# First loads in halves on two queues, seven token blocks per x tile in the opening loop, column sums ahead of the last x tile

### What is the reference?

```python
h = rms_norm(x, g_mix); proj = h @ w_in           # x: 1 x 1024 x 1024, float32
q, k, v of 8 stick-breaking heads and of 8 forgetting heads, forget logits, gates  <- proj
# stick-breaking, 8 heads, strictly causal
log_fail = where(strict, log_sigmoid(-z), 0)
after = cumsum(log_fail, reverse) - log_fail
w = where(strict, exp(log_sigmoid(z) + after), 0);  y_sb = w @ v
# forgetting attention, 8 heads: softmax(q.k/sqrt(d) + cumulated log forget) @ v, with q and k normed
x = x + (gateA * (y_sb @ w_o_sb) + gateB * (y_fx @ w_o_fox)) @ w_out
h = rms_norm(x, g_ffn); u = causal_conv3(h @ w_up); x = x + (silu(u1) * u2) @ w_down
```

### What does the change do?

SyncE first loads the eight columns of gains and the first half of the first weight tile, waits for that half, and then loads the next x tile, the second weight half and the rest of the small columns. The first x tile is loaded in two halves from ScalarE's queue. ScalarE and VectorE split the first tiles in halves. The opening loop covers seven token blocks for each x tile, the first tile in a group of four and a group of three; the column sums stand ahead of the last x tile. In the first six stick-breaking heads ScalarE makes max(z, 0) in a buffer of its own, and the scan adds it, in place of VectorE's pass of maximum and sum. The first key product group of the next pair no longer stands ahead of the values product of a pair's second head. The declarations of semaphores, and a rewritten condition on GpSimd that selects the same instructions in another form, are left out here.

```diff
...
 UNITS = 2 * (H + 1)
 SB_HALO, FX_HALO = H, 2 * H + 1
 HALO_AT = 72
+RELU_HEADS = H - 2
 DOWN_LAG, TAIL_LEAD = 4, 8
...
 ITEMS += [("w", w) for w in range(4, NW)]
 ITEM_OF_W = {n: i for i, (kind, n) in enumerate(ITEMS) if kind == "w"}
 ITEM_OF_X = {n: i for i, (kind, n) in enumerate(ITEMS) if kind == "x"}
+FIRST_X, FIRST_W = ITEM_OF_X[0], ITEM_OF_W[0]
 
 
 def whole(w):
...
                     sp.wait_ge(score_free, SB_HALO + H)
                 kind, n = ITEMS[i]
                 sp.dma_start(raw[RAW[i]], xt[n] if kind == "x" else wall[n]).then_inc(raw_in[RAW[i]], 16)
-            sp.dma_start(cols[:], cols_in).then_inc(cols_sem, 16)
-            for i in range(3):
+            first = raw[RAW[FIRST_W]]
+            sp.dma_start(cols[:, 0:KT], cols_in[:, 0:KT]).then_inc(gain_in, 16)
+            sp.dma_start(first[:, 0:HALF], wall[0][:, 0:HALF]).then_inc(first_w_in, 16)
+            sp.wait_ge(first_w_in, 16)
+            load(FIRST_W + 1)
+            sp.dma_start(first[:, HALF:W], wall[0][:, HALF:W]).then_inc(raw_in[RAW[FIRST_W]], 16)
+            sp.dma_start(cols[:, KT:NCOLS], cols_in[:, KT:NCOLS]).then_inc(cols_sem, 16)
+            for i in range(FIRST_W + 2, RAWS):
                 load(i)
             sp.dma_start(mats[:], mats_in[:, 0:2, :]).then_inc(mats_sem, 16)
             sp.dma_start(stage_t[:, 0:2 * P].rearrange("p (a b) -> p a b", a=2), mats_in[:, 2:4, :]).then_inc(masks_sem, 16)
             sp.dma_start(hmask[:], hmask_in).then_inc(masks_sem, 16)
             sp.dma_start(o_t[0:H, 0:S], pad_in).then_inc(pad_sem, 16)
-            for i in range(3, len(ITEMS)):
+            for i in range(RAWS, len(ITEMS)):
                 if i == ITEM_OF_W[WIDX["k", 2]]:
 
                     sp.wait_ge(f_dve, 3)
...
             pe.wait_ge(ones_set, 1)
             for n in range(WARM):
                 pe.matmul(pv[:, 0:P], ones[:], ones[:], start=True, stop=True)
-            pe.wait_ge(w_high, 2)
-            for part in range(3):
-                if part == 1:
-                    pe.wait_ge(*low_done(ITEM_OF_X[0]))
-                elif part == 2:
-                    split_ready(pe, 0)
-                for t in range(6):
-                    pe.matmul(v_bank[t], xhl[:, 0, part % 2, t * P:(t + 1) * P], parts(0)[part // 2][:, 0:HALF], start=part == 0, stop=False)
+            pe.wait_ge(first_x_high, 1)
+            pe.wait_ge(first_w_high, 1)
+            for ts, last in ((range(4), False), (range(4, TB - 1), True)):
+                for part in range(3):
+                    if last:
+                        pe.wait_ge(*low_done(FIRST_X))
+                    elif part == 1:
+                        pe.wait_ge(first_x_low, 1)
+                    elif part == 2:
+                        pe.wait_ge(first_w_low, 1)
+                    for t in ts:
+                        pe.matmul(v_bank[t], xhl[:, 0, part % 2, t * P:(t + 1) * P], parts(0)[part // 2][:, 0:HALF], start=part == 0, stop=False)
             for kt in range(1, KT):
+                if kt == KT - 1:
+
+                    pe.wait_ge(sq_added, KT - 1)
+                    for t in range(TB):
+                        mm = pe.matmul(pv[:, t:t + 1], prob_buf[2][:, t * P:(t + 1) * P], ones[:, 0:1], start=True, stop=True)
+                    mm.then_inc(col_summed, 1)
                 pe.wait_ge(*low_done(ITEM_OF_X[kt]))
                 split_ready(pe, kt // 2)
-                for t in range(6):
+                for t in range(TB - 1):
                     mm = v_sb(t, [kt])
                     if kt == KT - 1:
                         mm.then_inc(v_done, 1)
-
-            pe.wait_ge(sq_added, KT - 1)
-            pe.wait_ge(ones_set, 1)
-            for t in range(TB):
-                mm = pe.matmul(pv[:, t:t + 1], prob_buf[2][:, t * P:(t + 1) * P], ones[:, 0:1], start=True, stop=True)
-            mm.then_inc(col_summed, 1)
-            v_sb(6, range(KT)).then_inc(v_done, 1)
 
             pe.wait_ge(wf_low, 1)
             pe.wait_ge(col_ln, 1)
...
 
                 if p == 0:
                     pe.wait_ge(v_low, TB)
-                if p < 2:
-                    if p:
-                        pe.wait_ge(q_scaled, Q_AT[FX, 0] + 1)
-                    keys(p, 0, range(KT))
                 else:
-                    keys(p, 0, range(1, KT))
+                    pe.wait_ge(q_scaled, Q_AT[FX, p - 1] + 1)
+                keys(p, 0, range(KT))
                 if p == 0:
                     pe.wait_ge(f_summed, 2)
...
                     score(u)
                     if p and not n:
                         score_halo(p - 1)
-                        pe.wait_ge(q_scaled, Q_AT[FX, p] + 1)
-                        keys(p + 1, 0, range(1))
                         values(b)
             score_halo(PAIRS - 1)
 
 
             a, b = heads_of(PAIRS - 1)
-            keys(PAIRS, 0, range(1, KT))
+            pe.wait_ge(q_scaled, 2 * PAIRS)
+            keys(PAIRS, 0, range(KT))
             pe.wait_ge(k_staged, 2 * PAIRS)
             keys(PAIRS, 1, range(6))
             turn(a)
...
                     act.wait_ge(raw_in[RAW[i]], 16 * RAW_FILLS[i])
                     kind, w = ITEMS[i]
                     t = raw[RAW[i]]
+                    part = slice(HALF if i in (FIRST_X, FIRST_W) else 0, W)
                     if kind == "x":
-                        act.activation(xhl[:, w, 0, :], t, ACT.Copy, scale=cols[:, CG_MIX + w:CG_MIX + w + 1]).then_inc(w_high, 1)
+                        act.activation(xhl[:, w, 0, part], t[:, part], ACT.Copy, scale=cols[:, CG_MIX + w:CG_MIX + w + 1]).then_inc(w_high, 1)
                     else:
 
                         if PREV[w] is not None:
                             act.wait_ge(w_used, PREV[w] + 1)
                         elif slot_of(w)[0] == "x":
                             act.wait_ge(w_used, WIDX["branch", 0])
-                        act.activation(parts(w)[0], t, ACT.Copy).then_inc(w_high, 1)
-                    if i and ITEMS[i - 1][0] == "x":
+                        act.activation(parts(w)[0][:, part], t[:, part], ACT.Copy).then_inc(w_high, 1)
+                    if i == FIRST_W + 1:
+                        square(FIRST_X)
+                    elif i > FIRST_W and ITEMS[i - 1][0] == "x":
                         square(i - 1)
                 high_at[0] = max(high_at[0], n)
...
                 rows = slice(0, 2 * H if a == SB_HALO else P)
                 act.wait_ge(expd, a + 1)
                 act.activation(prob(a)[rows, :], prob(a)[rows, :], ACT.Ln, bias=1.0).then_inc(lned, 1)
+                if a < RELU_HEADS:
+
+                    if a:
+                        act.wait_ge(scanned, a)
+                    else:
+                        act.wait_ge(f_dve, 2)
+                    act.activation(prob_buf[2], scores_of(a), ACT.Relu).then_inc(relued, 1)
 
             def sb_end(a):
                 rows = slice(0, 2 * H if a == SB_HALO else P)
...
                 act.activation(otmp_h[0:HD, :, :], pvh[HD:P, :, 0, :], ACT.Copy)
                 act.activation(otmp_h[HD:P, :, :], pvh[0:HD, :, 1, :], ACT.Copy).then_inc(h_half, 1)
 
+            first = raw[RAW[FIRST_X]]
+            act.dma_start(first[:, 0:HALF], xt[0][:, 0:HALF]).then_inc(first_x_in, 16)
+            act.dma_start(first[:, HALF:W], xt[0][:, HALF:W]).then_inc(raw_in[RAW[FIRST_X]], 16)
             act.preload_act_table_set("natural_log_exp_and_others")
+            act.wait_ge(gain_in, 16)
+            act.wait_ge(first_x_in, 16)
+            act.activation(xhl[:, 0, 0, 0:HALF], first[:, 0:HALF], ACT.Copy, scale=cols[:, CG_MIX:CG_MIX + 1]).then_inc(first_x_high, 1)
+            act.wait_ge(first_w_in, 16)
+            act.activation(parts(0)[0][:, 0:HALF], raw[RAW[FIRST_W]][:, 0:HALF], ACT.Copy).then_inc(first_w_high, 1)
+            high_to(FIRST_W + 2)
             act.wait_ge(cols_sem, 16)
             act.wait_ge(eps_set, 1)
-            high_to(2)
             act.activation(wf[:, :, 0:4, :], wf_full, ACT.Copy).then_inc(wf_high, 1)
             high_to(13)
             act.wait_ge(col_summed, 1)
...
                         continue
                     kind, w = ITEMS[i]
                     t = raw[RAW[i]]
+                    part = slice(HALF if i in (FIRST_X, FIRST_W) else 0, W)
                     dve.wait_ge(w_high, HIGH_COUNT[i])
                     if kind == "x":
-                        dve.scalar_tensor_tensor(out=xhl[:, w, 1, :], in0=t, scalar=cols[:, CG_MIX + w:CG_MIX + w + 1],
-                                                 in1=xhl[:, w, 0, :].bitcast(F32), op0=ALU.mult, op1=ALU.subtract).then_inc(low_v, 1)
+                        dve.scalar_tensor_tensor(out=xhl[:, w, 1, part], in0=t[:, part], scalar=cols[:, CG_MIX + w:CG_MIX + w + 1],
+                                                 in1=xhl[:, w, 0, part].bitcast(F32), op0=ALU.mult, op1=ALU.subtract).then_inc(low_v, 1)
                     else:
                         hi, lo = parts(w)
```

(25 more changed lines are left out.)

### What does the profiler show before the change?

One profiled execution on the slowest core, in us unless ns is written; L12 is line 12 of the kernel. 1 busy time (PEld: TensorE's weight loads), 2 busy tenths in 40 slices (PEclk: granted clock), 3 DMA queues, 4 the chain that ended last, 5 costly groups with the idle time before them and its releaser, 6 DMA issues.

```text
span 469.3 us, 7664 instructions; the slowest of 8 cores (463.8 to 469.3 us)
## 1 busy us (share of the span) xinstructions
PE 455.5 (97%) x2998; PEld 402.8 (86%) x2998; DVE 282.0 (60%) x503; ACT 240.6 (51%) x410; POOL 26.7 (6%) x31
## 2 busy tenths in 40 slices
PE   5999999999998999999999999999999999999996
PEld 5788769887886888899988888898999999999994
DVE  1691415798988694834257584772422667666675
ACT  2890435579687586623163644556034445445453
POOL 0100000220201053000000000000000000000000
PEclk9799999999999899999999999999999999999999
DMA  7883002061101122113005162465899999999991
GB/s 228 253 245 119 2 0 91 0 228 45 60 31 46 45 90 80 57 46 135 1 36 186 48 178 91 148 219 172 272 304 327 307 315 323 305 328 328 306 306 46
DMA packets 21763, 74.45 MB, mean 159 GB/s; under 512 B 2352, under 2 KB 3776, under 8 KB 21728
## 3 DMA queue, kind: packets, MB, share of 16 engines
q1 hardware_dynamic: 19360, 68.91, 45.5%
q10 hardware_dynamic: 2368, 5.06, 3.2%
HBM read 73.40 MB, written 0.56 MB: 158 GB/s over the span
## 4 chain that ended last, share of the span: by engine, by line
PE 81%; DVE 7%; ACT 4%; DMA 3%; POOL 2%; issue 1%; SPq 0%; DVEq 0%; ACTq 0%; POOLq 0%
PE project L424 15%; PE scores L424 15%; PE turn_and_values L848 5%; PE project L461 4%; PE project L463 4%; PE project L462 4%; PE project L429 3%; PE project L430 3%; PE project L431 3%; PE turn_and_values L549 3%; PE scores L429 2%; PE scores L431 2%; PE scores L430 2%; PE scores L535 2%; DVE prob L1348 2%; DMA raw<-in_wall 2%
## 5 line engine op out<-in xcount | busy, mean ns | idle before, releaser
L461 PE MATMUL project<-x_split,ring_h 128*128 128x512 f32 x112 | 45.9, 410 | 2.9 <-POOL ring_l L406 2.9
L463 PE MATMUL project<-x_split,ring_l 128*128 128x512 f32 x112 | 44.0, 393 | 0.0
L462 PE MATMUL project<-x_split,ring_h 128*128 128x512 f32 x112 | 43.9, 392 | 0.0
L424 PEld LDWEIGHTS project<-own_x_scaled,raw 128*128 128x128 f32 x336 | 39.4, 190 | 2.9 <-DVE prob L1439 1.7
L424 PE MATMUL project<-own_x_scaled,raw 128*128 128x130 f32 x336 | 40.9, 276 | 0.0
L424 PEld LDWEIGHTS scores<-token_scale,raw 128*128 128x128 f32 x336 | 39.2, 190 | 0.7
L424 PE MATMUL scores<-token_scale,raw 128*128 128x130 f32 x336 | 39.7, 274 | 0.0
L1235 ACT ACTIVATE prob<-stage,cols 128x128 f32<-128x128 f32 x44 | 19.3, 486 | 29.3 <-DVE stage L1641 29.3
L429 PE MATMUL project<-ring_h,x_split 128*128 128x256 f32 (+1 forms) x112 | 33.3, 297 | 0.2 <-POOL ring_l L406 0.2
L431 PE MATMUL project<-ring_h,x_split 128*128 128x256 f32 (+1 forms) x112 | 32.9, 294 | 0.0
L430 PE MATMUL project<-ring_l,x_split 128*128 128x256 f32 (+1 forms) x112 | 32.9, 294 | 0.0
(11 more groups left out here) (253 smaller groups left out, 1034.4 us busy)
## 6 DMA issues: line engine op xcount, KB each, us to landing
raw<-in_wall SPq DMA_DIRECT2D x105, 512.0 KB, 6.2
attn_out<-in_wall SPq DMA_DIRECT2D x9, 512.0 KB, 6.3
raw<-in_xt SPq DMA_DIRECT2D x8, 512.0 KB, 5.0
cum<-in_wall SPq DMA_DIRECT2D x8, 512.0 KB, 6.1
raw<-neg_cum_forget ACTq DMA_DIRECT2D x4, 512.0 KB, 4.9
cum<-neg_cum_forget ACTq DMA_DIRECT2D x4, 512.0 KB, 5.4
prob<-in_xt ACTq DMA_DIRECT2D x1, 520.0 KB, 4.5
out<-attn_out ACTq DMA_DIRECT2D x1, 256.0 KB, 2.4
```

Source lines behind the costliest of these rows:

```text
L424: mm = pe.matmul(o[:, 0:T], raw[RAW[i]][:, kt * P:(kt + 1) * P], moving[:, kt, :], start=kt == first, stop=kt == last)
L461: pe.matmul(pjb[c], hi[:, kt, :], xh, start=kt == 0, stop=False)
L462: pe.matmul(pjb[c], hi[:, kt, :], xl, start=False, stop=False)
L463: mm = pe.matmul(pjb[c], lo[:, kt, :], xh, start=False, stop=kt == KT - 1)
```

### How long did it take before?

| | us |
|---|---|
| median of 3 runs | 471.19 (469.43 to 471.46) |
| the profiled execution, its own time | 471.07 |
| its span on the slowest core (core 5) | 469.3 |
| spans of all cores | 463.8 to 469.3 |
| granted TensorE clock, mean per core | 0.988 to 0.996 |
| busy TensorE (products) | 455.5 (97%) |
| busy VectorE | 282.0 (60%) |
| busy ScalarE | 240.6 (51%) |
| busy GpSimd | 26.7 (6%) |
| moved by DMA | 74.45 MB, mean 159 GB/s |

### Did it help?

Change in run time: -1.4%.

The changed kernel takes 463.88 us, median of 4 runs (463.37 to 464.33), against 470.31 us (468.89 to 471.46) of the kernel before on the same chip: a ratio of 0.9864, 95% interval 0.9829 to 0.9900, or 6.4 us less. The profiled execution took 464.32 us, with spans of 456.8 to 462.5 us. Core 5 is again the slowest.

A forecast was written before the change was run, and what follows sets the result against it. Where the change acts, TensorE was taken to bound the kernel, its operand supply deciding its start. Gain 7.4 us less 0.7 for supply, heads nothing: 471.2 - 6.7 = 464.5; predicted 464.3 us, between 461.5 and 467.8.

The forecast's parts named there:

- TensorE starts right behind its warming: Opening: both half tiles land near 5 us, are rounded before warming ends, and TensorE goes on at 7.1 us at full clock.
- The start removes 4.65 us of idle time and 2.8 us of slow clock, 7.4 us: Opening: starting real products at 7.1 instead of 11.81 us saves 4.65 us idle and 2.8 us slow clock, 7.4 us.
- Supply is tight between 12 and 22 us, for which 0.7 us are taken off: Opening loop: second halves and later tiles start after a queue wait, leaving little slack; 0.7 us off the gain.
- The seventh block only moves products into the loop: Opening loop: taking seven token blocks per x tile only moves products into the loop; no time counted.
- TensorE is nearly gapless in the heads, so nothing is counted there: Stick-breaking heads: a 1.24 us VectorE pass becomes about 1.06 on ScalarE, one filler product group goes; no gain counted.
- The strongest way to the other side: Opening: late half loads and starving splits stop TensorE twice, at half clock; filler gone, about 473 us; slower given 0.03.
- The sum: Whole kernel: 471.2 - 6.7 = 464.5 us, while the prediction given is 464.3 us.

### Why the time was forecast and its cause was not

The forecast said 464.3 us and the kernel took 463.88 us, but the gain came from another place than the one it was worked out from, so the agreement is luck: 6.7 us were forecast for the opening and nothing for the heads, and the opening gave nothing that is clear of the noise and the heads 6.6 us. The main cause is the end of a stall in the fourth pair of stick-breaking heads. GpSimd made the low part of the fifth key weight only after a copy that waited for TensorE's halo scores, and TensorE's next instruction needed that low part: 2.89 us of idle time and then a stretch at half clock. Moving GpSimd's copy alone gave 465.84 us (ratio 0.9892), moving TensorE's key product group alone 465.13 us (0.9875), both together 465.11 us. The rest is mostly the maximum moved to ScalarE (ratio 0.9964 alone, and 2.2 us of the heads' stretch once the stall is gone).

- **TensorE starts right behind its warming: right on six of eight cores, with little to spare.** It started at 7.32 us on the slowest core, where 7.1 had been forecast. But the first half of the first weight tile, estimated to land near 5 us, was rounded from 6.54 us there, 0.1 us in time for the end of the warming, and from 5.15 to 7.37 us over the cores; on two cores TensorE waited 0.7 and 0.8 us for it.
- **The start removes 4.65 us of idle time and 2.8 us of slow clock, 7.4 us: the step that failed for the opening.** With the opening alone the ratio was 1.0007 (0.9978 to 1.0037), where 6.7 us less would be 0.986. Two things went wrong. The first is the reading: 11.81 us, where real products started before the change, was the start on the slowest core of one execution, whose clock had also fallen; the eight cores started between 8.7 and 11.8 us, 10.2 on the mean, and in four later kernels with the old opening the means were 9.2 to 9.6. So there were about 2 to 3 us to be had, not 7.4. The second is the supply, in the next point.
- **Supply is tight between 12 and 22 us, for which 0.7 us are taken off: mis-sized.** Six of eight cores of the changed kernel stopped 1.7 to 2.8 us in all, four once and two twice, for the second x tile and for weights, because SyncE asked for the second x tile and the second half of the first weight tile only after the first half had landed. The two cores that did not stop are those where the first half was rounded earliest, from 5.15 and 5.29 us against 6.53 to 7.37. On the slowest core half clock followed, so the loop from the first product to the forget logits took 46.7 us (54.0 - 7.3), while cores 4 and 7, which did not stop, took 41.0 and 40.9 us. With SyncE's wait taken out of the changed kernel no core stopped there, and the forget logits started 1.7 us earlier on the mean (49.2 against 50.9).
- **"The seventh block only moves products into the loop": right.** A core without a stop needed 40.8 us from the first product to the forget logits before (8.9 to 49.7 on core 0), and 41.0 us after (7.9 to 48.9 on core 4).
- **TensorE is nearly gapless in the heads, so nothing is counted there: the step that failed for the heads,** and by the largest amount: from the first turned weights to the weighing of the halo they took 74.0 us instead of 80.6 on the mean of the cores. The busy share in 40 slices of the kernel before showed 9 nearly everywhere, but the list of TensorE's waits had one of 2.9 us for GpSimd's low part, and the window of 154 to 158 us had a clock of 0.57. The key product group was taken for filler worth keeping. For the fifth key weight it was the instruction that stood still. The moved maximum, a pass of 1.0 us on ScalarE, was also counted at nothing, and shortened the heads by 1.7 us with the stall in place and by 2.2 us without it.
- **The change on GpSimd was read as no change.** It moved one copy of 0.3 us behind a pass of 2.4 us, and alone gave 5.1 us.
- **The strongest way to the other side,** two stops and half clock in the opening, took place in part: of the six cores that stopped two did so twice (1.8 us in all on each), and half clock followed on one core. It ate the opening's gain and did not turn it into a loss.
- **The sum.** The forecast's own terms give 471.2 - 6.7 = 464.5 us, and its last line says 464.3; the 0.2 us have no term.

The Trainium skill's page "TensorE: Matmul & The Clock Gate", section "What's actually happening", puts it so that "the default state is throttled, and activity releases the throttle". The trace agrees on the slowest core of either kernel: the clock was 1.00 before the stop, it fell to half after TensorE had stood still for 2.77 us (opening of the changed kernel, 0.50 between 16 and 20 us) and for 2.89 us (fourth pair of the kernel before, 0.57 between 154 and 158 us), and while TensorE was busy it came back to 1.00 (between 24 and 28 us, and between 158 and 162 us). It did not fall on every core that stopped, as told below.

### What carries over to other kernels?

Read the list of an engine's waits for the whole span before sizing a change, and follow each wait back through the order of instructions on the engine that releases it: a small copy that waits for TensorE must not stand ahead of work that TensorE needs next. Take a start delay from all cores, not from the slowest core of one execution, which has been selected for its bad luck. When first loads are split to start earlier, keep the queue asking for the second halves, since a start gained without supply behind it is handed back as a stop.

### What did the runs show of the hardware that was not expected?

The same stop had different prices. TensorE stood still for 2.9 us ahead of the products of the fifth key weight on every core of three kernels: the kernel before, the one with the opening alone and the one with the maximum alone. In the kernel before, the mean clock between 140 and 165 us was 0.93 on seven cores and 0.86 on one; with the opening alone it was 1.00 on six cores and 0.93 on two, and with the maximum alone 0.93 on four and 0.86 on four. With the opening alone the heads took 78.8 to 79.0 us where the clock stayed up and 80.1 to 80.2 us where it fell, so the fall cost about 1.2 us. What decides whether the clock falls, these runs do not show.

GpSimd's low part of 128 x 1024 elements took 2.34 to 4.08 us as a single pass, and 6.75 us for two in a row on core 5 of the changed kernel, 3.4 us each; ScalarE's rounding of the same tile took 1.04 to 1.06 us. Some of that spread goes with what VectorE does: in the five kernels where VectorE makes the maximum and sum, the low parts of the third and fourth key weights took 2.8 and 3.2 us on every core, and in the three where ScalarE makes the maximum, 2.4 us. What makes GpSimd slower there, and what makes up the rest of the spread, these runs do not show.
